# A projection's 514 token columns, as spans of 512 and 2 instead of 258 and 256

## The chip, the cores and the metric

The kernel runs on the 8 cores of one Trainium2 chip. Every core runs the same program on its own data, and no core talks to another. The metric is the time of one execution on the slowest core, in microseconds (us): the median of the runs was 1625.87 us (1625.57 to 1627.25). The five engines of a core are TensorE (PE in the profile, with its weight loads under PEld), VectorE (DVE), ScalarE (ACT), GpSimd (POOL) and SyncE (SP).

## What is computed

The reference is one inference step of a decoder layer over a prompt of 512 tokens and 8 sample tokens: a normalised input goes through one combined projection `w_in` into RWKV-7 time mixing and differential attention, then come an output projection, cross-attention and a SwiGLU feed-forward part, each with a residual add. What matters here is the first part:

```
h = _rmsnorm(x, lp['norm_mix_g'])
pin = h @ lp['w_in']
pr = pin[..., :RWKV_PROJ]          # r, k, v and the low-rank inputs of decay, rate and gate
pq, pk, pv = ...                   # queries, keys and values of the attention
w_log = -softplus(-(w0 + tanh(wd) @ w2)) - 0.5
a = sigmoid(a0 + ad @ a2)
kk = kk * rsqrt(max(sum(kk * kk), 1e-24))
```

## The kernel before

Core c computes 64 prompt tokens and one sample token of its own. For these it needs keys, values and RWKV inputs of all prompt tokens up to its own, so every core projects 514 columns (`TOK`): 512 prompt columns, the earlier ones padded with zeros, one sample column, and one more zero column. Features lie on the partitions and tokens along the free dimension.

The program is a row of blocks; all engines finish one before the next begins. The input stage (16 to 499 us of the profile) holds the projection and the prompt's attention. The preparation stage (501 to 630 us) makes decays, rates and normalised keys for the recurrence, and gathers the pages of the cached keys and values for the sample. Then come the recurrence in 8 chunks, and all the rest on 65 columns.

**The input projection.** The weights come in 50 blocks of 128x2048 (1 MB each), listed by `in_blocks()`. SP loads a block (`in_raw`, L206), ACT makes its float32r high part (`in_high`, L212), DVE subtracts to get the low part (`in_low`, L216); three slots of each exist. The input is likewise split into `h_hi` (`ah`) and `h_lo` (`al`), each of 16 row tiles of 128. A product is the sum over 16 row tiles of three terms: high weight by high input, high weight by low input, low weight by high input. So a product runs 48 steps, and a step runs one matmul for each span of the columns (L590 to L591). The weight tile of 128x128 is the operand that is loaded into the array, and the columns of the span stream past it:

```
for s, (a, m) in enumerate(spans_of(kind)):
    mm = pe.matmul(ps[:, 2 * (turn[i] % 2) + s, 0:m], wt[:, k * 128:k * 128 + 128], at[:, k, a:a + m],
                   start=(n == 0), stop=(n == len(steps) - 1))
```

Each such call issues its own load, so the two matmuls of a step load the same weight tile twice. Of the 50 blocks, 33 are products over both spans: blocks 0, 2, 4, ... 14 and 16 to 23 (keys and values), and 17 of the RWKV part (block 24, block 26, and from 28 on two of every three). One block, number 25 ("own"), streams a single span of 68 columns: the gate needs only the core's own tokens. The other 16 (`q` and `r`, the groups, L538) turn the operands round: the 68 own columns are loaded and 512 weight columns stream past, 12 matmuls in a block.

Two PSUM banks hold a product, one for each span, and two pairs of banks take turns. DVE leaves the bank after a product (`evacuate`, L436; `shifted`, L413 for the RWKV part), once for each span, scaling by the norm `rstd`. PE's queue is in order: into the steps of a product the kernel puts, at fixed places, `sums()` (the column sums of squares for the norm, L563, once for each span; in block 2 behind step 36), and in blocks 17 to 28 the transposes, scores, weights and outputs of the attention (L507 to L523). The q group of block 3 waits for its low part, which is behind the norm in the queues of DVE and ACT.

**The preparation stage.** For each of 8 feature tiles and for each span there are three small float32 matmuls (L682, L687: key norm, decay, rate), which rotate through five banks; DVE (L790) or ACT (L733) empties each. In PE's queue the score matmuls of gathered pages (L664) follow the items of tiles 0 to 3.

Of the kernel before, what the change touches and what calls it, by code (L numbers as in the profile page):

```python
# [17 lines left out]
SEQ = 512  # L18
# [19 lines left out]
OWN0 = SEQ - CH  # L38
OWN = TOK - OWN0
NTOK = CH + 1  # L40
SPANS = [(0, 258), (258, 256)]


BLK = 2048
# [178 lines left out]
def decoder_kernel(nc, w, vec, con, mask, xt, xtok, g_fin, memt, kc, vc, mkc, mvc, s0, pages, w2a2, g2,  # L223
                   kv_o, y_o, wkv_p, wkv_s, shift, mk_o, mv_o):
    with ExitStack() as stack:
        def sem(name):
            return stack.enter_context(nc.semaphore(name))
# [17 lines left out]
        def C(name):  # L245
            return cn[:, CON[name][0]:CON[name][1]]
# [58 lines left out]
        def spans_of(kind):  # L305
            return [(OWN0 - 2, PAIR)] if kind == "own" else SPANS
        x_in = [sem(f"x_in{i}") for i in range(4)]
# [6 lines left out]
        def square_at(c, n):  # L314
            return kvf[:, 8 + 4 * c + (1 + (n - 1) % 3 if n else 0), :]
# [16 lines left out]
        with nc.Block() as block:  # L332
# [69 lines left out]
            def _(dve):  # L402
# [4 lines left out]
                def shifted(kind, t, src):  # L407

                    wide, n = kind == "rwkv", shifts.index((kind, t))
                    if n:  # L410
                        dve.wait_ge(SH.sem, SH.at(f"ps.{shifts[n - 1][1]}"))
                    for s, (a, m) in enumerate(spans_of(kind)):
                        ins = dve.tensor_tensor(p_row[:, 2 + a:2 + a + m], src[s], rstd[:, a:a + m], ALU.mult)  # L413
                    ins.then_inc(SH.next(f"p.{t}"), 1)
                    dve.wait_ge(SH.sem, SH.at(f"p.{t}"))
                    if kind != "own" or t >= RT:
                        dve.sem_inc(evac_done, 1)
                    a = 0 if wide else OWN0
                    dve.tensor_tensor(dif[:, a:SEQ], p_row[:, 1 + a:1 + SEQ], p_row[:, 2 + a:2 + SEQ], ALU.subtract)\
                       .then_inc(SH.next(f"dif.{t}"), 1)  # L420
                    prev = vt[:, VEC["shift"] + 2 * t:VEC["shift"] + 2 * t + 2]
                    dve.tensor_tensor(dif[:, SEQ:TOK], prev, p_row[:, 2 + SEQ:2 + TOK], ALU.subtract).then_inc(SH.next(f"dif_s.{t}"), 1)
                    dve.tensor_copy(last[:, t, :], p_row[:, 1 + SEQ:3 + SEQ]).then_inc(SH.next(f"last.{t}"), 1)
                    dve.wait_ge(SH.sem, SH.at(f"dif_s.{t}"))
                    to = rkv[:, t - RT, :] if wide else r_own[:, t, :] if t < RT else gd[:, :]
                    dve.scalar_tensor_tensor(to, dif[:, a:TOK], V("mu", t), p_row[:, 2 + a:2 + TOK], ALU.mult, ALU.add)\
                       .then_inc(SH.next(f"ps.{t}"), 1)

                def evacuate(i):
# [3 lines left out]
                    if kind in ("rwkv", "own"):  # L433
                        return shifted(kind, t, src)
                    for s, (a, m) in enumerate(SPANS):
                        ins = dve.tensor_tensor(kvf[:, t + (HEADS if kind == "v" else 0), a:a + m], src[s], rstd[:, a:a + m], ALU.mult)  # L436
# [39 lines left out]
                dve.wait_ge(ssq_done, 1)  # L476
                for s, (a, m) in enumerate(SPANS):
                    ins = dve.tensor_scalar(rstd[:, a:a + m], ps[:, 4 + s, 0:m], 1.0 / D, 1e-6, ALU.mult, ALU.add)
# [18 lines left out]
            def _(pe):  # L497
# [59 lines left out]
                def sums():  # L557

                    pe.wait_ge(cn_in, 16)
                    for c in range(2):  # L560
                        pe.wait_ge(added[c], len(SQ_OF[c]) - 1)
                        for s, (a, m) in enumerate(SPANS):
                            mm = pe.matmul(ps[:, 4 + s, 0:m], C("ones"), square_at(c, 0)[:, a:a + m], start=(c == 0), stop=(c == 1))  # L563
# [69 lines left out]
        with nc.Block() as block:  # L633
# [19 lines left out]
            def _(pe):  # L653
# [15 lines left out]
                for m_, (j, x_, s) in enumerate(items):  # L669
                    a, m = SPANS[s]  # L670
                    if m_ >= NB:
# [46 lines left out]
            def _(act):  # L718
# [8 lines left out]
                for j in range(RT):  # L727
                    if j + 1 < RT:
                        squares(j + 1)
                    for x_, to, bias in (("w", cum, "w0"), ("a", au, "a0")):  # L730
                        for s, (a, m) in enumerate(SPANS):
                            act.wait_ge(P.sem, P.at(f"{x_}{j}{s}"))
# [1234 lines left out]
```

## Time and profile before

| what | us |
|---|---|
| median of the runs (lowest to highest) | 1625.87 (1625.57 to 1627.25) |
| the profiled execution | 1634.96 |
| its span, first to last instruction (core 7) | 1633.2 |
| spans of the eight cores | 1612.9 to 1633.2 |
| PE busy, share of the span | 1497.1 (92%) |
| DVE busy, ACT busy | 949.5 (58%), 723.3 (44%) |

PE's bar is near full in nearly every slice of the span. A busy PE is not PE at its peak, because ends of matmuls are modelled; the distance from the start of one matmul to the start of the next tells what one costs. PEclk in the page is the granted share of TensorE's clock: 1.00 is 2.4 GHz and 0.50 is 1.2 GHz. In the timeline view, instructions of one line and operands that follow each other are merged into one row with their count, and such a row's shape is that of the first of them.

### The profile page before, as it was taken

The page shows a single profiled execution, that of the slowest core. Times are in us where ns is not written, and L with a number is a line of the kernel's source. Part 1 is how long each engine was busy: PE and PEld are TensorE (multiplying, and loading weights), DVE is VectorE, ACT ScalarE, POOL GpSimd, SP SyncE. Part 2 cuts the span into 40 slices and gives each one's busy share as a digit, 9 for nine tenths or more (in the row PEclk, how much of TensorE's full clock was granted, in tenths as well). Part 3 has the DMA queues.
Part 4 walks back from the last instruction along what each step waited for, and adds up shares of the span by engine and source line. Part 5 has one row for each costly group of instructions (what it writes and reads, how often), then busy time and mean ns, then how long its engine had stood idle before and what let it go on. Part 6 is the DMA issues. An engine that isn't in the chain of part 4 may idle for free.

```text
span 1633.2 us, 26605 instructions; the slowest of 8 cores (1612.9 to 1633.2 us)
## 1 busy us (share of the span) xinstructions
PE 1497.1 (92%) x11808; PEld 1114.4 (68%) x11808; DVE 949.5 (58%) x1031; ACT 723.3 (44%) x682; POOL 107.3 (7%) x109
## 2 busy tenths in 40 slices
PE   4899999999996788999889999998989999999996
PEld 4789999999993245888788877763445555555453
DVE  4543323445433445777676556562677887887775
ACT  5322221221221253555464436352566666666664
POOL 0100000000004500433200000000000000000000
PEclk9899999999997878999999999999999999999998
DMA  8234222533325701000077787688689999999994
GB/s 257 81 130 151 78 78 78 117 129 106 133 99 177 234 15 59 4 3 3 3 258 245 256 252 243 219 285 291 200 301 320 341 331 340 337 336 340 334 341 158
DMA packets 52970, 312.94 MB, mean 192 GB/s; under 512 B 7268, under 2 KB 11508, under 8 KB 18678
## 3 DMA queue, kind: packets, MB, share of 16 engines
q1 hardware_dynamic: 48216, 294.46, 54.2%
q0 software_dynamic: 4640, 16.79, 3.2%
q8 instruction: 93, 1.52, 0.4%
q14 instruction: 21, 0.17, 0.0%
HBM read 305.42 MB, written 5.81 MB: 191 GB/s over the span
## 4 chain that ended last, share of the span: by engine, by line
PE 27%; DMA 13%; DVE 5%; ACT 4%; issue 1%; DVEq 0%; ACTq 0%
DMA post_raw<-w 13%; PE ps L1667 9%; PE ps L1730 6%; PE ps L1745 5%; PE ps L1854 5%; DVE post_low L216 3%; ACT post_high L212 3%; PE ps L1812 1%; PE ps L1795 1%; ACT q_tokens L1400 0%; DVE x_tokens L1516 0%; DVE gate_sigmoid L1642 0%; DVE hidden_tokens L1645 0%; ACT L1402 0%; PE ps L1690 0%
## 5 line engine op out<-in xcount | busy, mean ns | idle before, releaser
L216 DVE TENSOR_TENSOR post_low<-post_raw,post_high 128x2048 fp32r<-128x2048 f32 x212 | 482.6, 2289 | 144.9 <-ACT post_high L212 144.6
L212 ACT ACTIVATE post_high<-post_raw 128x2048 fp32r<-128x2048 f32 x212 | 405.0, 1915 | 284.9 <-DMA post_raw<-w 185.1
L591 PE MATMUL ps<-h_hi,in_high 128*128 128x256 f32 (+2 forms) x1072 | 219.8, 285 | 19.6 <-DVE h_lo L468 15.7
L216 DVE TENSOR_TENSOR in_low<-in_raw,in_high 128x2048 fp32r<-128x2048 f32 x50 | 114.5, 2292 | 208.9 <-ACT in_high L212 208.9
L591 PE MATMUL ps<-h_hi,in_low 128*128 128x256 f32 (+2 forms) x1072 | 220.7, 286 | 0.0
L591 PE MATMUL ps<-h_lo,in_high 128*128 128x256 f32 (+2 forms) x1072 | 218.9, 285 | 0.0
L212 ACT ACTIVATE in_high<-in_raw 128x2048 fp32r<-128x2048 f32 x50 | 95.7, 1915 | 264.5 <-DMA in_raw<-w 264.5
L591 PEld LDWEIGHTS ps<-h_hi,in_high 128*128 128x128 f32 x1072 | 170.0, 192 | 22.2 <-DVE in_low L216 20.0
L591 PEld LDWEIGHTS ps<-h_hi,in_low 128*128 128x128 f32 x1072 | 168.0, 192 | 6.5 <-issue 6.5
L591 PEld LDWEIGHTS ps<-h_lo,in_high 128*128 128x128 f32 x1072 | 167.9, 192 | 0.0
L1854 PE MATMUL ps<-post_high,act_hi 128*65 128x512 f32 x352 | 100.4, 408 | 17.1 <-DVE post_low L216 13.4
L1854 PE MATMUL ps<-post_high,act_lo 128*65 128x512 f32 x352 | 97.0, 398 | 0.0
L1133 PE MATMUL ps<-inverse 64*64 64x64 f32 x2560 | 92.2, 222 | 4.5 <-ACT inverse L943 2.2
L1854 PE MATMUL ps<-post_low,act_hi 128*65 128x512 f32 x352 | 95.4, 393 | 0.0
L1133 PEld LDWEIGHTS ps<-inverse 64*64 64x64 f32 x2560 | 82.0, 135 | 13.7 <-ACT inverse L943 6.3
L1854 PEld LDWEIGHTS ps<-post_high,act_hi 128*65 128x65 f32 x352 | 43.4, 137 | 63.9 <-DVE post_low L216 31.6
L1730 PE MATMUL ps<-mem_hi,post_high 128*128 128x256 f32 x256 | 73.2, 286 | 2.6 <-DVE post_low L216 2.6
L1730 PE MATMUL ps<-mem_lo,post_high 128*128 128x256 f32 x256 | 72.6, 284 | 0.0
L1730 PE MATMUL ps<-mem_hi,post_low 128*128 128x256 f32 x256 | 72.5, 283 | 0.0
L1854 PEld LDWEIGHTS ps<-post_high,act_lo 128*65 128x65 f32 x352 | 48.3, 137 | 34.7 <-issue 1.6
L1854 PEld LDWEIGHTS ps<-post_low,act_hi 128*65 128x65 f32 x352 | 47.7, 136 | 33.9 <-issue 0.4
L1667 PE MATMUL ps<-post_high,hidden_hi 128*65 128x512 f32 x176 | 49.4, 402 | 8.6 <-DVE post_low L216 8.0
(311 smaller groups left out, 2000.7 us busy)
## 6 DMA issues: line engine op xcount, KB each, us to landing
post_raw<-w SPq DMA_DIRECT2D x212, 1024.0 KB, 11.0
in_raw<-w SPq DMA_DIRECT2D x50, 1024.0 KB, 5.4
k_v_lora<-xt SPq DMA_DIRECT2D x4, 1028.0 KB, 16.0
mem<-memt SPq DMA_DIRECT2D x1, 2048.0 KB, 10.9
mk_o<-mem_keys SPq DMA_DIRECT2D x1, 2048.0 KB
cached_mem_keys<-mkc SPq DMA_DIRECT2D x1, 2048.0 KB, 16.8
cached_mem_values<-mvc SPq DMA_DIRECT2D x1, 2048.0 KB, 23.4
mv_o<-mem_values SPq DMA_DIRECT2D x1, 2048.0 KB
```

Source lines behind the costliest of these rows:

```text
L212: act.activation(self.hi_of(i), self.raw[i % self.slots][:, :], ACT.Copy).then_inc(self.hi_done, 1)
L216: dve.tensor_tensor(self.lo_of(i), self.raw[i % self.slots][:, :], self.hi_of(i).bitcast(f32), ALU.subtract).then_inc(self.lo_done, 1)
L591: mm = pe.matmul(ps[:, 2 * (turn[i] % 2) + s, 0:m], wt[:, k * 128:k * 128 + 128], at[:, k, a:a + m], start=(n == 0), stop=(n == len(steps) ...
L1133: mm = pe.matmul(ps[rows, 4 * q + b, n * CH:n * CH + CH], sl[rows, left, j, :], sl[rows, right, j, :], start=True, stop=True)
L1667: mm = pe.matmul(ps[T, banks[n], :], at[:, k, 0:NTOK], wt[:, n * 512:n * 512 + 512], start=(first and y == 0), stop=(last_ and y == 2))
L1730: mm = pe.matmul(ps[:, mem_bank("mk", n), 0:MEM], wt[:, k * 128:k * 128 + 128], mem[:, k, :], start=(k == 0 and y == 0), stop=(k == KT - 1 ...
L1745: mm = pe.matmul(ps[:, mem_bank("mv", n // 4) + m, :], mem[:, 4 * (n % 4) + k, m * 128:m * 128 + 128], wt[:, k * 512:k * 512 + 512], start ...
L1795: mm = pe.matmul(ps[cols, h // 2, h % 2 * MEM:h % 2 * MEM + MEM], qT[:, 4 * h + e, cols], keys[:, 4 * h + e, :], start=(e == 0), stop=(e = ...
L1812: mm = pe.matmul(ps[rows_, DOWN[h], :], pT[:, 2 * h + m, rows_], vals[:, m, 512 * h:512 * h + 512], start=(m == 0), stop=(m == 1))
L1854: mm = pe.matmul(ps[T, 2 * (n % 2) + c // 4, :], at[:, c % 4 * 4 + k, 0:NTOK], wt[:, k * 512:k * 512 + 512], start=(c % 4 == 0 and y == 0 ...
```

## The change

One constant is different. It is read wherever the kernel loops over spans: in the steps of the 33 products, in `sums()` and the norm, in the evacuation, and in the items of the preparation stage. `own` and the groups have their own column ranges and are not touched. The number of instructions stays the same.

```diff
-SPANS = [(0, 258), (258, 256)]
+SPANS = [(0, SEQ), (SEQ, 2)]
```

## Rows read from the trace of the kernel before

**Rows 1.** The page: its span, TensorE's busy time, a weight split of the input stage.

```profile
span 1633.2 us, 26605 instructions; the slowest of 8 cores (1612.9 to 1633.2 us)
...
PE 1497.1 (92%) x11808; PEld 1114.4 (68%) x11808; DVE 949.5 (58%) x1031; ACT 723.3 (44%) x682; POOL 107.3 (7%) x109
...
L216 DVE TENSOR_TENSOR in_low<-in_raw,in_high 128x2048 fp32r<-128x2048 f32 x50 | 114.5, 2292 | 208.9 <-ACT in_high L212 208.9
```

**Rows 2.** Busy time by stretch (start:end, length, busy us per engine, granted clock, DMA).

```profile
core 7: us, PE busy (x) PEld busy (x) DVE busy (x) ACT busy (x) POOL busy (x), PEclk, DMA share, GB/s
64.50:280.70 216.20, 214.25 (x1690) 200.50 (x1689) 73.86 (x94) 52.73 (x51) 0.00 (x0) 1.00 0.30 103
280.70:286.30 5.60, 5.60 (x52) 5.60 (x51) 2.31 (x6) 0.46 (x1) 0.00 (x0) 1.00 0.58 187
286.30:289.70 3.40, 3.40 (x18) 3.40 (x17) 1.91 (x1) 1.46 (x1) 0.00 (x0) 0.51 0.45 70
289.80:501.40 211.60, 208.30 (x1647) 198.23 (x1646) 97.14 (x170) 44.92 (x29) 0.00 (x0) 1.00 0.37 111
586.20:593.00 6.80, 6.80 (x32) 6.80 (x33) 2.25 (x3) 6.74 (x5) 0.00 (x0) 0.50 0.00 0
```

**Rows 3.** The product of block 34 alone, line 591, same view.

```profile
357.00:368.40 11.40, 11.40 (x96) 11.40 (x96) 1.00 0.44 159
```

**Rows 4.** Timeline of PE and PEld in block 25, own (start, length, instruction).

```profile
280.75 0.27 PE L591 MATMUL ps<-h_lo,in_high 128*128 128x68 f32 x1
280.83 0.19 PEld L591 LDWEIGHTS ps<-h_hi,in_low 128*128 128x128 f32 x1
280.86 0.28 PE L591 MATMUL ps<-h_hi,in_low 128*128 128x68 f32 x1
```

**Rows 5.** Timeline of PE at the sums in block 2.

```profile
49.98 1.98 PE L563 MATMUL ps<-keys_values,cn 128*128 128x258 f32 x8
51.80 0.28 PE L566 MATMUL ps<-lam_tmp,cn 128*128 128x2 f32 x2
51.93 0.49 PE L591 MATMUL ps<-h_hi,in_high 128*128 128x258 f32 x2
52.26 0.40 PE L591 MATMUL ps<-h_lo,in_high 128*128 128x258 f32 x2
```

**Rows 6.** The chain that ended last, in order of time (start, us).

```profile
1021.52 16.81 PE ps L1745 x72
```

**Rows 7.** Line 701 in all: tiny matmuls in the preparation stage.

```profile
L701 PE MATMUL ps<-combine,sample_scores x32: 348/356/356, 586.2 to 592.8; 16*128 16x8 f32 x32
```

**Rows 8.** Timeline of PE from the start to block 3.

```profile
15.68 0.77 PE L591 MATMUL ps<-h_hi,in_high 128*128 128x258 f32 x2 [15.68 <-DVE h_lo L468]
16.25 0.63 PE L591 MATMUL ps<-h_lo,in_high 128*128 128x258 f32 x2
16.67 0.63 PE L591 MATMUL ps<-h_hi,in_low 128*128 128x258 f32 x2
...
38.73 0.80 PE L591 MATMUL ps<-h_hi,in_high 128*128 128x258 f32 x2 [3.91 <-DVE in_low L216]
...
59.67 0.69 PE L538 MATMUL ps<-in_high,h_hi 128*68 128x512 f32 x1 [4.61 <-DVE in_low L216]
60.17 0.63 PE L538 MATMUL ps<-in_high,h_lo 128*68 128x512 f32 x1
60.59 0.63 PE L538 MATMUL ps<-in_low,h_hi 128*68 128x512 f32 x1
```

**Rows 9.** Timeline of PE in block 26.

```profile
285.99 0.51 PE L591 MATMUL ps<-h_hi,in_high 128*128 128x258 f32 x2
290.96 0.60 PE L507 MATMUL ps<-cn,keys_values 128*128 128x128 f32 x4
292.50 0.50 PE L591 MATMUL ps<-h_hi,in_low 128*128 128x258 f32 x2
```

**Rows 10.** Timeline of PE in the preparation stage.

```profile
544.64 1.14 PE L682 MATMUL ps<-kk_sq,cn 128*128 128x258 f32 x4
```

## The prediction

> **What bounds the kernel now.** I read the page first: TensorE is busy for 1497.1 of 1633.2 us [rows 1]. Then the busy time by stretch, to see whether that holds in the stages that the change touches: in the input stage TensorE is busy for 214.25 of 216.20 us and for 208.30 of 211.60 us, DVE for 74 and 97, ACT for 53 and 45 [rows 2]. A weight split costs DVE 2.3 us per block, and DVE waits 208.9 us ahead of its splits, for ACT's [rows 1], which is slack. So this stage is as long as TensorE's own queue, and whatever a step costs more there lengthens it.
>
> What a step costs is the distance between starts. The product of block 34 runs its 96 matmuls in 11.40 us [rows 3]: 0.2375 us for a pair of 258 and 256 columns with its two loads, 0.119 for each matmul. Two rows tell what a load costs when hardly anything streams. In block 25 each matmul of 68 columns stands 0.11 us behind the one before, and so do the loads [rows 4]. And the program holds the new case itself, in float32: two matmuls of 2 columns (L566, 51.80 us) stand between eight long ones and a product. Two of them and the product's first pair take 52.26 - 51.80 = 0.46 us [rows 5]; less 0.24 for the pair, 0.22 is left, 0.11 each. So a load of 128 columns takes 0.11 us and one load is hidden behind the matmul that streams before it, which is why 0.119 is possible with 257 columns; a matmul that streams 2 columns hides nothing of the load behind it.
>
> **The change part by part.** *The steps of the 33 products.* No instruction goes or comes; 1584 pairs (33 x 48) become one matmul of 512 and one of 2. The first has a row in a later stage, with loads of 128 too: 16.81 / 72 = 0.2335 us [rows 6]. Behind it the load for the 2 columns is hidden. Behind the 2 columns the load for the next step is not: 0.112 more. A pair is 0.3455 us instead of 0.2375, and a product 16.6 us instead of 11.4: +5.2 us. 31 products (all but the first two, which have waits beside them) give +161 us. From below, everything hidden: 0.2335, a gain of 0.004 a pair. From above, nothing hidden: two loads and 514 columns in line, 0.112 x 2 + 0.2335 = 0.4575. Rows 5 are the nearest to the new stream, and I stay with them.
>
> The Trainium skill (TensorE: Matmul & The Clock Gate, Back-to-back issue gap) lists a matmul of 1 to 64 columns at some 60 cycles, about 25 ns, between starts. By it a pair would be 0.2585 us, and this term +33 us, an estimate from that page.
>
> *What hangs on the products.* DVE, which evacuates, is busy for a third of the stretch [rows 2]; a product that takes longer gives it more room, and 512 and 2 columns are as many as 258 and 256. Blocks arrive at the pace of the slots that the products free. Nothing waits anew; the waits for loads and splits only shrink.
>
> *The granted clock.* It decides the rest, because the rows show both levels. While block 25 ran its 68-column matmuls without a pause, the clock was 1.00, and in the next stretch 0.51 [rows 2]: a full queue of loads does not hold the upper level. Block 26, at pairs of 258 and 256, brought it back. From 586.2 to 593.0 us, with a load of 128 and 8 columns each time and no pause, it stayed at 0.50 throughout [rows 2, 7]. The first product also starts low: its rows stand 0.42 apart for a pair [rows 8], instead of 0.24. At the low level a load takes 6.8 / 32 = 0.213 us [rows 2, 7], a matmul of 512 columns 0.42 to 0.43 [rows 8], so the new pair 0.64. No row shows whether pairs of 512 and 2 raise a low clock. One end: they do, as the pairs of today. The other: they don't, and it stays low until a group, whose 512-column matmuls bring it back (block 3 starts low at 59.67 [rows 8], and the stretch from 64.50 has 1.00 [rows 2]). I take the second, by a narrow margin: all that raised it today were pairs and groups whose loads are hidden, and the new pair has a bare load in it, as block 25 and the stretch at 586.2 have. At the high level I take it that the clock holds; what it costs if it doesn't is the last rival.
>
> *The start.* Block 0 at the low level takes 48 x 0.64 = 30.7 us, from 15.7 to 46.4. Block 1, a group, runs 12 matmuls of 0.43 at most, to 51.5, and raises the clock. Block 2 no longer waits for its low part (38.73 [rows 8]). Its 36 steps ahead of the sums take 12.4 us, the sums with the two tiny ones about as long as today (49.98 to 51.93 [rows 5]: 512 stream instead of 258 and 256, and four loads show), to 66.0 us. From their end to block 3 it was 59.67 - 51.93 = 7.7 us through the norm, ACT's split and DVE's. So block 3 starts at 73.7 instead of 59.67: +14 us. If the clock rises as it does today, block 0 ends at 34, block 2 starts at 38.73 as before, the sums end at about 53, and this is +1.
>
> *Block 26.* Its first 14 steps lie ahead of the attention of head 7 and took 290.96 - 285.99 = 5.0 us, part of it low [rows 9]. At 0.64 they take 9.0, and the transposes and scores behind them 3.1 instead of 1.5, which then raise the clock; the other 34 steps take 11.7. Together 23.8 instead of some 14.9 us: 4 us more than the 5.2 already counted.
>
> *The preparation stage.* Per tile and kind, four passes of a float32 matmul cost 1.14 us today with both spans [rows 10]; four passes of the same 514 columns in all, with two loads of 0.11 showing, are about 0.2 more. 24 of them, some hidden behind page transfers and ACT: 0 to +6 us, I take +2. Emptying a bank of 512 and one of 2 costs what two halves cost: 0.
>
> Sum: 161 + 14 + 4 + 2 = +181 us. On the profiled execution that is 1634.96 + 181 = 1816; that execution is 9 us above the median, so the forecast for the median is 1626 + 181 = 1807 us.
>
> **The rivals.** *The clock rises as today.* Same pairs, no long low stretch: 161 + 1 + 0 + 2 = +164, 1790 us. For it: every low stretch that TensorE met with dense matmuls was short [rows 2]. Against it: none of those matmuls had a bare load between them. 25%.
>
> *Both loads are hidden.* If TensorE can hold two tiles ahead, both loads (0.224) fit behind 512 columns (0.2335), and the change gains 0.004 a pair: 1584 x 0.004 = 6 us, 1620 us. That holds while the 2 columns cost under 0.002 us; from 0.002 to 0.006 the time can't be told from before, and above that it loses. For it: today one load a matmul is hidden, and 0.2335 is longer than two loads. Against it: loads that stand 0.11 apart and no closer [rows 4], and 0.11 for each 2-column matmul [rows 5]. 5%, of which 3 faster, 1 same, 1 slower.
>
> *Nothing is hidden.* If a load can't run beside a matmul of its own rows, a pair is 0.4575, +0.22 x 1584 = +348 us, 1974 us. Against it: today's pair holds two loads, 0.224 us in line, and in its 0.2375 [rows 3] all of its columns stream as well. 3%. The Trainium skill (TensorE: Matmul & The Clock Gate, The mechanism) says that a load overlaps a running matmul only where the row groups differ, and here every tile takes all rows; the trace disagrees, with that 0.2375.
>
> *The clock stays low past the groups.* From block 26 on, 17 products at 30.7 instead of 16.6: +240 us more, 2047 us; from the start, 33 x (30.7 - 11.4) = +637, 2263 us. Against it: block 3 [rows 2, 8]. 5%.
>
> **How the numbers follow.** The forecast has 52%, its own range 1780 to 1830: down to 0.216 for the 512 columns, half of the low level's 0.43 (0.017 x 1584 = 27 us), and up by some 23 us for a low stretch that lasts longer. The four rivals have 25, 5, 3 and 5%, and 10% are left for mixtures, slower ones than the forecast mostly. The range of 1765 to 1850 holds the forecast, the first rival and half the mixtures. Faster by over 0.2% (what a measurement of this kernel can tell from no change, 3.3 us) is 3%, within it 2%, slower 95%: all cases but one are slower.
>
> **What would show it.** Each step: starts of 512-column rows on L591 0.35 us apart, and the load behind each 2-column matmul starting with it. The pair at 0.24 to 0.26 would show the second rival, 0.46 the third. The clock: low from the start to block 1 and from block 25 into block 26 for the forecast, four short dips for the first rival. Block 3 starts at 73.7 or at 61. The preparation stage would be 0 to 6 us longer. The forecast is wrong if TensorE's share in the input stage falls through waits for anything but its own loads.

## The result, and the profile after

| | before | after |
|---|---|---|
| median of the runs, us | 1626.56 (1625.57 to 1629.94, 4 runs) | 1799.61 (1797.73 to 1802.48, 4 runs) |
| the profiled execution, us | 1634.96 | 1799.14 |
| PE busy, us | 1497.1 | 1675.8 |

The change makes the kernel slower by 10.6%: the ratio is 1.1061 [1.1039, 1.1084], +173 us. The forecast was 1807, from 1765 to 1850.

One thing is needed to read the numbers below: the first four experiments ran on a chip on which the kernel before took 1649.46 us, and their traces show a granted clock of 0.81 in stretches of the later stages, so they are read by their ratios and by distances in the input stage; of the variant with 448 and 66 columns only the input stage is read, because its profile comes from a disturbed execution.

The page of the kernel after shows where to look. The span, the busy times and the weight split answer to [rows 1]:

```profile
span 1797.4 us, 26605 instructions; the slowest of 8 cores (1782.8 to 1797.4 us)
...
PE 1675.8 (93%) x11808; PEld 1223.4 (68%) x11808; DVE 950.1 (53%) x1031; ACT 722.9 (40%) x682; POOL 102.7 (6%) x109
...
L216 DVE TENSOR_TENSOR in_low<-in_raw,in_high 128x2048 fp32r<-128x2048 f32 x50 | 114.5, 2293 | 221.9 <-ACT in_high L212 221.9
```

The instructions are as many as before, and DVE and ACT are busy for the same time. PE alone is busy for 179 us more. A split still takes 2.29 us, and DVE idles 13 us longer ahead of its splits.

The busy time by stretch, of the kernel after, answers to [rows 2]; columns as there (start:end, length, busy us and instructions of each engine, granted clock, DMA):

```profile
core 5: us, PE busy (x) PEld busy (x) DVE busy (x) ACT busy (x) POOL busy (x), PEclk, DMA share, GB/s
14.20:44.90 30.70, 30.70 (x97) 26.05 (x97) 23.27 (x25) 20.66 (x31) 5.24 (x5) 1.00 0.49 163
...
69.80:76.60 6.80, 6.07 (x15) 3.72 (x16) 5.35 (x5) 2.05 (x2) 0.00 (x0) 0.50 0.23 94
76.60:365.60 289.00, 288.72 (x1687) 243.47 (x1686) 74.14 (x94) 52.70 (x51) 0.00 (x0) 1.00 0.23 77
365.60:370.20 4.60, 4.60 (x44) 4.60 (x42) 2.31 (x6) 0.00 (x0) 0.00 (x0) 1.00 0.43 153
370.20:383.80 13.60, 13.60 (x46) 10.30 (x46) 5.51 (x8) 4.42 (x3) 0.00 (x0) 0.50 0.64 143
383.80:667.90 284.10, 284.10 (x1627) 242.26 (x1628) 91.48 (x157) 42.45 (x26) 0.00 (x0) 1.00 0.23 78
```

PE pauses for 0.28 us in all in the two long stretches, and both are longer than before for about the same number of matmuls: 289.0 us for 1687 against 216.2 for 1690, 284.1 for 1627 against 211.6 for 1647. The first row is block 0: 96 matmuls and one row more in 30.70 us, 0.64 a pair. (Its 1.00 is no reading: the trace has no clock record so early. The level is read from the distance of the rows, below.) The stretch at 370.20, the end of block 25 and the first part of block 26, has 13.6 us at 0.50, where there were 3.4 at 0.51.

Two views of single steps say what a pair costs. Timeline of PE and of PEld at the upper level, kernel after (start, length, instruction, number merged); these answer to [rows 3]:

```profile
339.61 0.48 PE L591 MATMUL ps<-h_hi,in_low 128*128 128x512 f32 x2
339.95 0.48 PE L591 MATMUL ps<-h_hi,in_high 128*128 128x512 f32 x2
340.30 0.49 PE L591 MATMUL ps<-h_lo,in_high 128*128 128x512 f32 x2
...
339.93 0.30 PEld L591 LDWEIGHTS ps<-h_hi,in_high 128*128 128x128 f32 x2
340.27 0.30 PEld L591 LDWEIGHTS ps<-h_lo,in_high 128*128 128x128 f32 x2
340.62 0.30 PEld L591 LDWEIGHTS ps<-h_hi,in_low 128*128 128x128 f32 x2
```

A pair of 512 and 2 stands 0.34 to 0.35 us behind the one before. The two loads of a PEld row belong to one step: the first is for its 512 columns, the second, 0.11 us later, for its 2. In the unmerged records the first starts 3 ns after the 2-column matmul of the step before, so nothing but those 2 columns streams beside it. The second runs beside the 512 columns. A matmul of 512 is 0.48 long here; where its load is hidden it is 0.39 (an experiment below), so the rest of its load lies in its row.

Timeline of PE at the start, at block 3, and where block 25 passes into block 26, kernel after; these answer to [rows 8] and [rows 9] (in square brackets the idle time ahead and what ended it):

```profile
14.16 0.77 PE L591 MATMUL ps<-h_hi,in_high 128*128 128x512 f32 x2 [14.16 <-DVE h_lo L468]
14.79 0.78 PE L591 MATMUL ps<-h_lo,in_high 128*128 128x512 f32 x2
...
70.53 0.70 PE L538 MATMUL ps<-in_high,h_hi 128*68 128x512 f32 x1 [3.35 <-DVE in_low L216]
...
370.05 0.28 PE L591 MATMUL ps<-h_lo,in_high 128*128 128x68 f32 x1
370.16 0.38 PE L591 MATMUL ps<-h_hi,in_low 128*128 128x68 f32 x1
370.35 0.41 PE L591 MATMUL ps<-h_hi,in_high 128*128 128x68 f32 x1
...
371.63 0.78 PE L591 MATMUL ps<-h_hi,in_high 128*128 128x512 f32 x2
372.27 0.78 PE L591 MATMUL ps<-h_lo,in_high 128*128 128x512 f32 x2
...
380.59 1.09 PE L507 MATMUL ps<-cn,keys_values 128*128 128x128 f32 x4
...
383.52 0.64 PE L591 MATMUL ps<-h_hi,in_low 128*128 128x512 f32 x1
```

Pairs 0.64 us apart (14.16, 14.79) are the low level, 1.2 GHz. Within block 25 the clock falls: 68 columns stand 0.11 apart up to 370.16, and 0.21 behind it. Block 26 inherits that and stays at 0.64 a pair through all its 14 steps ahead of the attention; behind the transposes and scores (380.59 to 383.52) the clock is up again.

Over all eight cores, medians of the starts of blocks in the two traces (us):

| | before | after | later by |
|---|---|---|---|
| block 0 | 15.4 | 15.2 | -0.2 |
| block 3 | 57.7 | 72.7 | 15.0 |
| last matmul of the projection | 497.2 | 668.6 | 171.4 |
| a plain product, start to start | 11.483 | 16.507 | 5.024 |
| block 26, start to the next start | 15.2 | 23.7 | 8.5 |

The 171.4 us add up: 31 products by 5.02 are 156, the start 15, block 26 beyond its share 3.5, and 3 come off again where waits shrank. Block 0 takes 30.7 us.

### The profile page after: what moved, and what is told of

Same layout as the page of the kernel before. It is cut to its first block and busy times, and to the rows that moved or that the text cites. A ratio compares the mean times of both kernels' runs of the same rounds, so it can differ in the third digit from the quotient of the medians.

```text
span 1797.4 us, 26605 instructions; the slowest of 8 cores (1782.8 to 1797.4 us)
## 1 busy us (share of the span) xinstructions
PE 1675.8 (93%) x11808; PEld 1223.4 (68%) x11808; DVE 950.1 (53%) x1031; ACT 722.9 (40%) x682; POOL 102.7 (6%) x109
## 5 line engine op out<-in xcount | busy, mean ns | idle before, releaser
L591 PE MATMUL ps<-h_hi,in_high 128*128 128x2 f32 (+2 forms) x1072 | 265.3, 328 | 14.2 <-DVE h_lo L468 14.2
L591 PE MATMUL ps<-h_lo,in_high 128*128 128x2 f32 (+2 forms) x1072 | 267.0, 330 | 0.0
L591 PE MATMUL ps<-h_hi,in_low 128*128 128x2 f32 (+2 forms) x1072 | 265.5, 328 | 0.0
L413 DVE TENSOR_TENSOR p_row<-ps,rstd_mix 128x512 f32<-128x512 f32 (+2 forms) x43 | 14.9, 380 | 118.0 <-PE ps L591 111.0
## 6 DMA issues: line engine op xcount, KB each, us to landing
k_v_lora<-xt SPq DMA_DIRECT2D x4, 1028.0 KB, 14.5
```

## The experiments

The leading theory (A): a matmul hides only as much of the load behind it as it streams, so each 2-column matmul leaves a load of 128 columns bare, 0.11 us. Beside it (B): the new pairs leave TensorE's clock at the level that they find, which costs the start and block 26. Rivals are named in what was expected.

**The size of the second span.** If a whole load shows behind 2 columns, part of one shows behind 66 or 130. One edit each:

```diff
-SPANS = [(0, SEQ), (SEQ, 2)]
+SPANS = [(0, 384), (384, 130)]     # the other kernel: [(0, 448), (448, 66)]
```

> Spans of 384 and 130 columns, everything else as in the changed kernel. Bare-load theory (a matmul hides of the next load only as much as it streams): 384 columns at 0.2335/512 per column are 0.175 us, the 130 columns (0.06 us) are shorter than the load behind them (0.112 us), so a pair takes 0.287 us, a product 13.8 us, 2.3 us more than before; 33 of them give +76 us, 1703 us. If the clock also stays low in blocks 0 and 26, up to 10 us more. Rival (what costs is a matmul of 2 columns, by itself or by the switch between a long and a tiny one): 130 columns are no tiny matmul, the pair stays near 0.24 us and the time near 1627 us.

Measured: ratio 1.0426 [1.0393, 1.0459], by that some 1696 us (+69). A product takes 13.772 us, 0.2869 a pair.

> Spans of 448 and 66 columns. Bare-load theory: 0.2045 + 0.112 = 0.3165 us a pair, 15.2 us a product, 33 x 3.7 = +123 us, 1749 us, and 10 to 18 us more if the clock stays low in blocks 0 and 26. Rival (tiny matmuls): 66 columns are 33 times 2, so most of the loss should be gone, under 1660 us.

Measured: ratio 1.0748 [1.0714, 1.0783], by that 1748 us (+122). A product takes 15.079 us, 0.3141 a pair.

Both pairs are the first span at 0.2335 per 512 columns plus one load: 0.175 + 0.112 = 0.287 for 384, 0.204 + 0.112 = 0.316 for 448. So a second matmul of 130 columns, of 66 and of 2 adds the same 0.11 us: what streams in it is free as long as it is shorter than the load behind it. The first span pays for its columns, the second for the load. The 69 us are 7 less than 33 products by 2.29 us. The traces show where those went: block 3 starts at 56.4 us, no later than before (57.7), since block 0 takes the 16 us that it took before and block 2 waited for its low part [rows 8]; and blocks 8, 16 and 37, which hold waits, grew by 2.4 us less than the others in all. Of the 10 to 18 us that a low clock was to add for 448 and 66, some 10 may be in the +122. By the next rows, six cores left the low level early and two did not; the projection ends 111 us later than before on the six (their median), and 120 and 124 on the two, and the slowest core sets the time.

The two also speak on B. Timeline of PE in block 0, first of 384 and 130 columns, then of 448 and 66 on one of the two cores on which it took longest:

```profile
18.04 0.73 PE L591 MATMUL ps<-h_hi,in_low 128*128 128x384 f32 x2
18.58 0.59 PE L591 MATMUL ps<-h_hi,in_high 128*128 128x384 f32 x2
19.00 0.45 PE L591 MATMUL ps<-h_lo,in_high 128*128 128x384 f32 x2
19.29 0.45 PE L591 MATMUL ps<-h_hi,in_low 128*128 128x384 f32 x2
```

```profile
39.97 0.78 PE L591 MATMUL ps<-h_lo,in_high 128*128 128x448 f32 x2
40.55 0.78 PE L591 MATMUL ps<-h_hi,in_low 128*128 128x448 f32 x2
41.14 0.72 PE L591 MATMUL ps<-h_hi,in_high 128*128 128x448 f32 x1
```

With 384 and 130 the distance falls from 0.54 to 0.29 at 19 us, and on every core it falls within block 0. With 448 and 66 the clock rose in block 0 between 19 and 28 us on six cores, but on two the pairs were still 0.58 apart at 41 us. So a bare load alone does not keep the clock low, as both pairs have one; the nearer the pair comes to 512 and 2, the less surely it rises.

**The number of 2-column matmuls.** The same 512-column matmuls with fewer of the short ones (the edit also moves the `stop` flag to the last short matmul that is left):

```diff
                         for s, (a, m) in enumerate(spans_of(kind)):
+                            if s == 1 and n:          # the other kernel: if s == 1 and n % 3:
+                                continue
```

> Spans of 512 and 2, but the matmul of 2 columns runs in the first of the 48 steps of a product only; the other 47 steps leave the sample column and the zero column out of the sum. Bare-load theory: a step is the 512-column matmul alone, 0.2335 us with its load hidden, 11.2 us a product, 33 x 0.27 = 9 us less than before, and the clock rises as it did before: 1617 us. Rival (the long matmul itself is dearer in this stage than in the later one, or the clock falls for another reason): 1640 us or more.

Measured: ratio 0.9968 [0.9952, 0.9985], -5 us; a product takes 11.279 us, 0.2 less than today's, which is 7 us over 33.

> As before this one, but the 2-column matmul runs in every third step (high weight by high input), 16 in a product; two of the three terms of the sample column are left out. Bare-load theory: the loss goes by the number of 2-column matmuls: 16 x 0.344 + 32 x 0.2335 = 13.0 us a product, 33 x 1.5 = +50 us, 1676 us. Rival (the long matmul pays, whatever stands between): 1740 us or more.

Measured: 1690.23 us in the traced run (1693.36 is the median of two runs), against 1649.46: some +41 us, with no interval. A product takes 12.914 us, 1.43 more than today's, which is 47 us over 33; as with 384 and 130, block 3 starts no later than before (57.0 us), and the blocks with waits grow less. The 50 expected went by 13.0 us a product.

Timeline of PE, with one short matmul in a product, and with one in three steps (the short ones are merged into the rows with x2):

```profile
170.01 0.39 PE L593 MATMUL ps<-h_hi,in_low 128*128 128x512 f32 x1
170.24 0.39 PE L593 MATMUL ps<-h_hi,in_high 128*128 128x512 f32 x1
170.47 0.39 PE L593 MATMUL ps<-h_lo,in_high 128*128 128x512 f32 x1
```

```profile
169.82 0.39 PE L593 MATMUL ps<-h_hi,in_high 128*128 128x512 f32 x2
170.07 0.48 PE L593 MATMUL ps<-h_lo,in_high 128*128 128x512 f32 x1
170.39 0.39 PE L593 MATMUL ps<-h_hi,in_low 128*128 128x512 f32 x1
170.62 0.40 PE L593 MATMUL ps<-h_hi,in_high 128*128 128x512 f32 x2
```

Without short matmuls a step is 0.23 us, and its load is hidden. With one in three, three steps take 0.80 us (169.82 to 170.62), 0.10 more than three times 0.2335. From products: (12.914 - 11.279) / 15 = 0.109 us for each of the 15 more, and (16.507 - 11.279) / 47 = 0.111 for each of the 47 more in the kernel after. The cost goes with their number, one load each.

**Which load is bare.** Both kernels halve a load, by using 64 weight columns in 46 of the 48 steps: in the first kernel in the 2-column matmul, in the second in the 512-column one.

```diff
+                            c = 64 if s == 1 and 0 < n < len(steps) - 1 and kind != "own" else 128   # the other kernel: s == 0
-                            mm = pe.matmul(ps[:, bank, 0:m], wt[:, k * 128:k * 128 + 128], ...
+                            mm = pe.matmul(ps[0:c, bank, 0:m], wt[:, k * 128:k * 128 + c], ...
```

Here `bank` stands for `2 * (turn[i] % 2) + s`, and the dots for the rest of the call, which stays.

> The changed kernel, but 46 of the 48 matmuls of 2 columns in a product load 64 weight columns instead of 128, so that half of the sample column's features are left out there; the matmuls of 512 columns are as they were. Bare-load theory: the narrower load lies behind 512 columns and was hidden anyway; the load that shows is the next one, of 128: no change, 16.5 us a product, 1800 us. Rival (a matmul of 2 columns pays for its own load, or by its own size): 46 x 0.055 = 2.5 us a product less, 33 x 2.5 = 84 us less, 1716 us.

Measured: ratio 1.1047 [1.1014, 1.1081], 1797.76 us; a product takes 16.437 us.

> The other way round: 46 of the 48 matmuls of 512 columns in a product load 64 weight columns, so half of the prompt's features are left out there; the matmuls of 2 columns are as in the changed kernel. Bare-load theory: the load that shows is now of 64, half as long (0.056 us); 512 columns stream as long as before: 2.5 us a product less, 13.9 us, 1716 us. Rival (a tiny matmul has a least time of its own, 0.11 us, whatever is loaded behind it): 16.5 us a product, 1800 us.

Measured: ratio 1.0474 [1.0444, 1.0504], 1705.94 us; a product takes 14.034 us.

Timeline of PE, narrow in the 2-column matmul; then PE and PEld, narrow in the 512-column matmul:

```profile
179.98 0.49 PE L592 MATMUL ps<-h_hi,in_high 128*128 128x512 f32 x2
180.33 0.48 PE L592 MATMUL ps<-h_lo,in_high 128*128 128x512 f32 x2
```

```profile
180.44 0.43 PE L592 MATMUL ps<-h_lo,in_high 128*64 128x512 f32 x2
180.73 0.43 PE L592 MATMUL ps<-h_hi,in_low 128*64 128x512 f32 x2
...
180.71 0.25 PEld L592 LDWEIGHTS ps<-h_hi,in_low 128*64 128x64 f32 x2
```

Halving the load ahead of the 2 columns leaves the pair at 0.35: that load was hidden. Halving the load ahead of the 512 columns, the one behind the 2, brings 0.29, and the product loses (16.507 - 14.034) / 46 = 0.054 us a step, half a load. This names the load, where the counts above named only its size. One rival is left: that 512 columns stream faster past 64 loaded columns. The groups speak against it. Timeline of PE in one of them, kernel after, where 512 columns stream past 68 loaded ones:

```profile
171.22 0.39 PE L538 MATMUL ps<-in_high,h_hi 128*68 128x512 f32 x1
171.45 0.39 PE L538 MATMUL ps<-in_high,h_lo 128*68 128x512 f32 x1
```

They stand 0.23 us apart, as with 128 loaded columns. The kernel ended 10 us below what was expected, because its clock rose within block 0, at 19 to 22 us, as that of 384 and 130 did, and its block 26 took 17.8 us instead of 23.7. So the same 512 and 2 columns raise the clock when half of the bare load is gone.

**The low clock, taken away at three blocks.** Blocks 0, 2 and 26 keep the spans of before, all others have 512 and 2:

```diff
+HALVED = [(0, 258), (258, 256)]
-        def spans_of(kind):
-            return [(OWN0 - 2, PAIR)] if kind == "own" else SPANS
+        def spans_of(kind, i=None):
+            return [(OWN0 - 2, PAIR)] if kind == "own" else HALVED if i in (0, 2, 26) else SPANS
 ...
```

The other lines of this edit hand the block's number on, so that the evacuation of these blocks uses the same spans.

> The changed kernel with spans of 258 and 256 in blocks 0, 2 and 26 alone. Clock theory: these blocks take what they took before (13.4, 16.0 and 14.6 us), block 3 starts at about 58 to 60, and 30 products at +5.0 us are left: 1626 + 150 = 1776 us, 24 us under the changed kernel. Rival (the low stretches cost nothing beyond the pairs): 3 x 5 = 15 us under it, 1785 us.

Measured: ratio 1.0919 [1.0901, 1.0938], 1775.73 us, 24 us less than after. Block 3 starts at 56 to 58.6 us, block 26 takes 14.5 to 16.4. These are 15 us at the start and 8 in block 26: nearly all that the three blocks had lost, at both levels.

**The low clock, taken away alone.** The spans stay, and matmuls whose result nobody reads run ahead of blocks 0 and 2. In the first kernel they begin as soon as `vt` is loaded, in the second not before block 0's high part is there:

```diff
+                    if i in (0, 2):
+                        pe.wait_ge(vt_in, 16)        # the other kernel: pe.wait_ge(W.hi_done, 1)
+                        for _ in range(28 if i == 0 else 14):        # the other kernel: 6 if i == 0
+                            pe.matmul(ps[:, 6, 0:NVEC], vt[:, 0:128], vt[:, :], start=True, stop=True)
```

> The changed kernel with extra float32 matmuls whose result nobody reads: 28 ahead of block 0, while TensorE waits for the first weights, and 14 ahead of block 2, where it waits for that block's low part. Clock theory (pairs of 512 and 2 keep the level that they meet, but do not raise a low clock): block 0 runs at the upper level, 16.5 us instead of 30.6, block 2 starts at about 39 instead of 50, block 3 at about 62 instead of 72.7: 1788 us, 11 us less than the changed kernel. Rival (the low level in block 0 has another cause, the transfers of the start or the first activity of the core): block 0 stays near 30 us, the time at 1800 us or above.

Measured: ratio 1.1127 [1.1107, 1.1148], 1809.92 us, slower than without them. First the spans and clocks of two cores; then the busy time by stretch, on core 0 and on core 3, with the columns as above:

```profile
core 0: 1781.1 us, clock 0.969
...
core 3: 1806.7 us, clock 0.951
```

```profile
14.80:31.30 16.50, 16.50 (x97) 14.38 (x97) 12.25 (x16) 9.99 (x14) 0.00 (x0) 1.00 0.89 304
```

```profile
10.50:67.00 56.50, 53.97 (x263) 47.10 (x261) 32.54 (x38) 31.06 (x42) 6.35 (x5) 0.81 0.47 153
70.60:172.00 101.40, 101.40 (x500) 86.51 (x499) 26.29 (x19) 18.52 (x11) 0.00 (x0) 0.81 0.27 94
173.00:376.00 203.00, 203.00 (x1212) 172.00 (x1210) 51.72 (x81) 35.65 (x41) 0.00 (x0) 1.00 0.19 64
```

In this execution it did what was expected on cores 0, 1, 4 and 5: block 0 in 16.6 us, block 3 at 60.9 to 62.3, spans of 1774.6 to 1786.5. On cores 2, 3, 6 and 7 the granted share was 0.81 for some 160 us; block 0 took 19 us there, but a product 18.9 instead of 16.5 in the blocks up to some 160 us, and their spans (1798.0 to 1806.7) set the time. B stood on four cores; the expected time did not come, for a reason that neither theory had.

> The run with extra matmuls ahead of blocks 0 and 2 again, but 6 instead of 28 ahead of block 0, and only once the first block's high part is made, about 3 us ahead of block 0. If the granted 0.81 that four cores showed from 10 us on came of the long burst on all cores, it stays away, block 0 runs at the upper level (16.5 us) on all cores and the kernel takes 1788 us. Rival (any burst of this kind at the start brings it): 0.81 again on some cores, 1805 us or above. If six are too few to raise the clock, block 0 takes 30 us as in the changed kernel, 1800 us.

Measured: ratio 1.1008 [1.0978, 1.1038], 1791.55 us, 8 less than after. Timeline of PE at the start of that kernel, and its first group:

```profile
11.44 4.28 PE L575 MATMUL ps<-vt 128*128 128x201 f32 x12 [11.44 <-ACT in_high L212]
15.36 0.60 PE L595 MATMUL ps<-h_hi,in_high 128*128 128x512 f32 x2
15.81 0.48 PE L595 MATMUL ps<-h_lo,in_high 128*128 128x512 f32 x2
16.16 0.48 PE L595 MATMUL ps<-h_hi,in_low 128*128 128x512 f32 x2
...
62.00 0.45 PE L538 MATMUL ps<-in_high,h_hi 128*68 128x512 f32 x1 [3.35 <-DVE in_low L216]
```

The second pair starts 0.45 behind the first, the third 0.35 behind the second: pairs of 512 and 2 hold the upper level where they find it. Block 0 takes 16.6 to 17.7 us on every core, block 3 starts at 61 to 63.9, and no stretch shows 0.81. So the low clock by itself, with the pairs as they are, cost some 8 us at the start by the times, and 10 by the start of block 3 (62.5 instead of 72.7, medians of the cores).

**The preparation stage alone.** The kernel before, with the new spans in three loops of that stage:

```diff
+WIDE = [(0, SEQ), (SEQ, 2)]
-                    a, m = SPANS[s]
+                    a, m = WIDE[s]
 ...
```

The other lines of this edit do the same in the loops of ACT and DVE that empty the banks.

> The kernel before, with spans of 512 and 2 in the preparation stage alone. The forecast said 0 to +6 us, +2 taken: 1628 us. Rival (the coarser items cost nothing, because the stage waits for pages and for the score matmuls; the two traces differ by -1 us there): within 1 us of before.

Measured: ratio 1.0014 [1.0002, 1.0026], +2.3 us (0.3 to 4.2). That agrees with the +2 expected, but the rival is not shut out: it allows 1 us. In the three traces, from the last matmul of the projection to the first behind the preparation stage, it is 125.1 us before, 124.5 here and 125.5 in the kernel after (medians of the cores).

No version beat the kernel before. The only one below it, one short matmul in a product, leaves the sample column out of 47 steps: 0.2 us a product, 0.004 a step, is what 512 columns in one matmul gain there, and 0.11 a step is what carrying the last two columns beside them costs.

## Why the prediction was right or wrong, step by step

*PE's queue sets the stage.* Right. PE pauses for 0.28 us in the two long stretches after, 573 us together, and the last matmul of the projection comes 171 us later, of a whole of 173.

*A bare load behind every 2-column matmul.* Right, and shown by the runs: its size by the number of short matmuls (0.109 and 0.111), its place by the load that was halved, and its end by the spans of 66 and 130, which cost no more. The Trainium skill (TensorE: Matmul & The Clock Gate, Back-to-back issue gap) has some 25 ns for a matmul of this width; the 0.111 us measured with a load for each is over four times that, and the +33 us worked out from it are refuted for this kernel.

*The term of the pairs.* The mechanism was right, the term 5 us too large: 161 against 156. Today's pair was taken as 0.2375, from a window cut around 96 rows [rows 3], and start to start over all plain products it is 11.483 / 48 = 0.2392. The new one came out at 0.3439, not 0.3455. So 0.1047 more a pair instead of 0.108.

*"The waits for loads and splits only shrink", costed at nothing.* This step missed a gain. On PE's path there was such a wait: in blocks 8, 16 and 37 PE comes to `turned` (L554) before ACT has copied the group (L397), because that copy stands behind a weight split in ACT's queue. Timeline of PEld there in block 8, on the slowest core of each, first of before, then of after:

```profile
98.69 0.33 PEld L554 LDWEIGHTS ps<-cn,exps 68*128 68x128 f32 x4 [1.22 <-ACT exps L397]
```

```profile
121.26 0.33 PEld L554 LDWEIGHTS ps<-cn,exps 68*128 68x128 f32 x4 [0.49 <-ACT exps L397]
```

The pause fell from 1.22 to 0.49 us: slower products gave ACT the time. Over all cores, blocks 8 and 16 grew by 1.3 us less than the others, and block 37 by 0.6: 3 us in all.

*The start.* +14 forecast, +15 measured, block 0 in the 30.7 us worked out. The choice of "stays low" over "rises as today" was made by a narrow margin, and for a reason that fell: pairs of 384 and 130 have a bare load too and raise the clock. So this step came out right by luck more than by its reason. What it is in the pair of 512 and 2 that keeps it low stays open; with half of the bare load gone the same columns raise it. That the clock stays low, and costs time, is shown: by block 0 and block 26 after, by the warmed start (-8 us) and by three halved blocks (-24, of which up to 15 are the pairs themselves).

*Block 26.* 23.8 us forecast, 23.7 measured; but before it took 15.2, not 14.9, so 3.5 us beyond its share, not 4.

*The preparation stage.* +2 taken from 0 to +6; alone it measured +2.3, with 0.3 to 4.2, so its size is known only roughly.

*The sum.* 156 + 15 + 3.5 - 3 + 2.3 = 174 against 173 measured. The forecast of 181 was 8 too high, by the pairs (5) and the unseen wait (3), and the rest cancels. The likeliest rival, the clock that rises as today, named 1790. The warmed kernel took 1791.55, but not by that rival's terms: its block 3 starts some 5 us later than before instead of 1, and its block 26 still runs low (23.8 us). So this near match is in part luck.

## What to carry to other kernels

Where each matmul loads its own weights, split the columns so that every matmul streams at least as long as the load behind it takes. Here that was 0.11 us for 128 loaded columns, the time of some 240 columns by an estimate from 0.2335 us for 512. A second matmul of 2 columns took the time of a whole load, and so did one of 66 or 130. Read the cost from the distance between starts and not from the count of instructions, which had not changed here. Where a stretch begins at TensorE's low clock, look at what the next matmuls are: pairs of 384 and 130 that began low at 15 us stood at the upper distance from 19 us on, and pairs of 512 and 2 stayed low through the 31 us of block 0.

## What the runs showed that was not expected

A burst of 28 float32 matmuls on all eight cores, ahead of block 0, was followed by a granted share of 0.81 on cores 2, 3, 6 and 7 from some 10 to 172 us, and not on 0, 1, 4 and 5; 6 such matmuls that began later brought none. By the mean granted clocks, which are 0.948 to 0.956 on some cores and 0.964 to 0.971 on the others, the four executions of that kernel had it on cores 2, 3, 6 and 7 twice, on 2 to 7 once and on 4 to 7 once: always on both cores of a neighbouring pair. The Trainium skill (TensorE: Matmul & The Clock Gate, Seeing it yourself) tells of a limiter that takes a whole die to 13/16 of its clock once three of its cores run dense matmuls. The level agrees, 0.81; the reach agrees in part: one whole die (cores 4 to 7) had it in two executions of the four, but in the profiled one two cores of each die had it and two had not. The same 0.81 came without a burst on the chip of the first four experiments, in the later stages and, in the kernel with one short matmul in a product, on cores 6 and 7 from 26 to 33 us. What sets it off here, and why it let go at 172 us, was not tried.

Pairs of 512 and 2 columns did not raise a low clock in the 31 us of block 0, and did not lose the upper level in stretches of 289 and 284 us.
